# Another order of the input blocks in a convolution mixer, the pooled product behind the first taps, and 12 instead of 13 taps on TensorE

## The edit

The units are projected in the order 2, 4, 0, 1, 3, 5, so that the first two groups' values and gates come first and the pooled features third and fourth. The stream of weights follows the same order. TensorE takes the pooled product after its taps of group 0 instead of ahead of all taps, and has 12 taps a group; VectorE has 19. VectorE takes 32 taps in the loop over the units, four behind each split of the last four units (24 before, in the last two units). Then come 18 taps (12 before), the low parts of the pooled product, and the remaining 26 (36 before). GpSimd waits for the pooled features at their new place.

```diff
-IN_ORDER = (0, 1, 2, 4, 3, 5)
+IN_ORDER = (2, 4, 0, 1, 3, 5)
...
-TE_TAPS = 13
+TE_TAPS = 12
+TAPS_BEFORE_POOL = 12
...
         project_tensor(k, "w_in_2", 6 * layer + u, 4 + q % 4, ("mix", layer) if q == 0 else None)
-    w = k.raw_unit("pool_w_2", layer, P, 4 * P)
-    k.pe.wait_ge(*k.landed(k.unit["pool_w_2", layer]))
-    k.pe.wait_ge(*k.mix_pool.at((layer, "dd")))
-    for g in range(4):
-        ins = mm(k, k.bank[g][:, 0:T], w[:, g * P:(g + 1) * P], t.dd[:, g, :], True, True)
-        ins.then_inc(*(k.mix_mm.step((layer, "pool", g)) if g < 3 else k.raw_taken.step(("pool_w_2", layer))))
     k.pe.wait_ge(*k.mix_pool.at((layer, "taps")))
...
         ins.then_inc(*k.mix_mm.step((layer, "taps", g)))
+        if g == 0:
+            pooled_tensor(k, t, layer)
...
+def pooled_tensor(k, t, layer):
+
+    w = k.raw_unit("pool_w_2", layer, P, 4 * P)
+    k.pe.wait_ge(*k.landed(k.unit["pool_w_2", layer]))
+    k.pe.wait_ge(*k.mix_pool.at((layer, "dd")))
+    for g in range(4):
+        ins = mm(k, k.bank[g][:, 0:T], w[:, g * P:(g + 1) * P], t.dd[:, g, :], True, True)
+        ins.then_inc(*(k.mix_mm.step((layer, "pool", g)) if g < 3 else k.raw_taken.step(("pool_w_2", layer))))
...
         split_lo(k, "w_in_2", 6 * layer + u, 0)
-        some(taps, 8 if q > 3 else 0)
+        some(taps, 4 if q > 1 else 0)
         split_lo(k, "w_in_2", 6 * layer + u, 1)
-        some(taps, 8 if q == 4 else 0)
+        some(taps, 4 if q > 1 else 0)
...
-    some(taps, 2 * (CONV_WIDTH - TE_TAPS) - 24)
+    some(taps, 2 * (CONV_WIDTH - TE_TAPS) - 32 + TAPS_BEFORE_POOL)
     split_lo(k, "pool_w_2", layer)
...
-    some(taps, 2 * (CONV_WIDTH - TE_TAPS))
+    some(taps, 2 * (CONV_WIDTH - TE_TAPS) - TAPS_BEFORE_POOL)
...
-    k.pool.wait_ge(*k.mix_act.at((layer, "in", 1)))
+    k.pool.wait_ge(*k.mix_act.at((layer, "in", IN_ORDER.index(1))))
```

## What the kernel has to compute

```python
u = x @ w_in[i]                         # 1024 -> 512 pooled + 512 value + 512 gate
y_pool = pool_mixer(u_pool, pool_w[i], pool_scale[i])
y_conv = conformer_conv(u_val, u_gate, ...)
mix = concatenate([y_pool, y_conv]) @ w_out[i]

def pool_mixer(u, w_grp, scale):        # 4 groups, windows 2, 4, 8, 16
    d = trailing_window_mean(u) - u
    return einsum('bsgc,gcd->bsgd', d, w_grp) * scale

def conformer_conv(a, gate, w_dw, b_dw, g_ln, b_ln, w_pw):
    v = a * sigmoid(gate)
    y = depthwise_conv(v, w_dw, width=31) + b_dw
    return silu(layer_norm(y, g_ln, b_ln)) @ w_pw
```

## Where the time went without the edit

| what | value |
|---|---|
| median time, three runs | 2728.96 us |
| profiled execution, its time | 2738.52 us |
| its span | 2737.0 us |
| granted TensorE clock over the span | 0.985 |
| TensorE busy | 2635.5 us (96%) |
| VectorE busy | 2068.2 us (76%) |
| ScalarE busy | 1614.9 us (59%) |
| GpSimd busy | 226.1 us (8%) |
| TensorE starts the first mixer's projections | at 1210.32 us |
| GpSimd's window sums in the first mixer | 1224.34 to 1238.75 us |
| first mixer's pooled product on TensorE | at 1246.44 us, 1.89 us |
| granted clock, 1622 to 1643 us (second mixer) | 0.92 |
| granted clock, 1275 to 1295 us (same stage, first mixer) | 1.00 |

### Profiler output for the unedited kernel

How to read it: one execution, slowest core, us unless ns; L and a number is a source line. 1 busy time by engine, 2 the same in 40 slices (tenths; PEclk the granted TensorE clock), 3 DMA queues, 4 the chain that set the end, 5 groups by cost and what they waited for, 6 DMA issues and landing times.

```text
span 2737.0 us, 43598 instructions
## 1 busy us (share of the span) xinstructions
PE 2635.5 (96%) x17668; PEld 2290.9 (84%) x17668; DVE 2068.2 (76%) x2973; ACT 1614.9 (59%) x2394; POOL 226.1 (8%) x229
## 2 busy tenths in 40 slices
PE   8999899999899999999999898999999999999997
PEld 7989789899787779998899896888888888888886
DVE  6667776776744557668655686999999999999995
ACT  5556455555332235543555535877787778778785
POOL 1102000000011117011600010000000000000000
PEclk9999999999999999999999999999999999999999
DMA  7553245455331125543355433999999999899992
GB/s 272 185 185 110 106 169 185 172 183 185 113 106 67 66 92 185 185 166 116 135 186 185 145 130 122 378 351 349 352 375 351 349 351 366 335 364 363 352 375 82
DMA packets 84605, 604.91 MB, mean 221 GB/s; under 512 B 9400, under 2 KB 9528, under 8 KB 12016
## 3 DMA queue, kind: packets, MB, share of 16 engines
q1 hardware_dynamic: 82016, 594.05, 58.9%
q10 hardware_dynamic: 2032, 4.85, 0.5%
q0 software_dynamic: 352, 3.15, 0.3%
HBM read 600.96 MB, written 1.05 MB: 220 GB/s over the span
## 4 chain that ended last, share of the span: by engine, by line
PE 88%; DVE 9%; ACT 2%; issue 1%; DMA 1%; ACTq 0%; DVEq 0%
PE bank L428 86%; DVE arena L2266 2%; DVE weights_lo L418 2%; PE bank L2856 1%; DVE arena L1200 1%; ACT weights_hi L410 1%; DVE rstd L479 1%; DMA x_T<-in_x 0%; DVE x_T L734 0%; DVE arena L2289 0%; DVE arena L555 0%; DVE arena L1202 0%; ACT x_T L546 0%; DVE arena L2980 0%; PE bank L1869 0%
## 5 line engine op out<-in xcount | busy, mean ns | idle before, releaser
L418 DVE TENSOR_TENSOR weights_lo<-raw_weights,weights_hi 128x1024 fp32r<-128x1024 f32 x816 | 1004.1, 1249 | 389.5 <-ACT weights_hi L410 383.9
L410 ACT CAST weights_hi<-raw_weights 128x1024 fp32r<-128x1024 f32 x816 | 849.5, 1050 | 333.4 <-PE bank L428 319.1
L428 PE MATMUL bank<-source,weights_hi 128*128 128x512 f32 (+1 forms) x3040 | 876.7, 356 | 43.0 <-DVE weights_lo L418 18.2
L428 PE MATMUL bank<-source,weights_lo 128*128 128x256 f32 x2400 | 682.2, 284 | 0.0
L428 PEld LDWEIGHTS bank<-source,weights_hi 128*128 128x128 f32 x3040 | 541.8, 194 | 130.6 <-issue 28.0
L428 PEld LDWEIGHTS bank<-source,weights_lo 128*128 128x128 f32 x2400 | 463.2, 193 | 0.1
L418 DVE TENSOR_TENSOR weights_lo<-arena,weights_hi 128x1024 fp32r<-128x1024 f32 x278 | 336.5, 1225 | 32.0 <-ACT weights_hi L410 28.5
L410 ACT CAST weights_hi<-arena 128x1024 fp32r<-128x1024 f32 x278 | 292.2, 1053 | 56.5 <-PE bank L428 40.3
L428 PE MATMUL bank<-weights_hi,source 128*128 128x512 f32 (+1 forms) x1024 | 309.6, 386 | 3.4 <-issue 2.8
L428 PE MATMUL bank<-hidden_hi,weights_hi 128*128 128x256 f32 x912 | 258.3, 283 | 0.0
L428 PE MATMUL bank<-hidden_lo,weights_hi 128*128 128x256 f32 x912 | 258.1, 283 | 0.0
(11 more groups left out here) (317 smaller groups left out, 3387.0 us busy)
## 6 DMA issues: line engine op xcount, KB each, us to landing
raw_weights<-in_exp_in SPq DMA_DIRECT2D x134, 1024.0 KB, 5.4
arena<-in_exp_in SPq DMA_DIRECT2D x90, 1024.0 KB, 5.4
raw_weights<-in_exp_w SPq DMA_DIRECT2D x67, 1024.0 KB, 5.3
arena<-in_exp_w SPq DMA_DIRECT2D x45, 1024.0 KB, 5.6
raw_weights<-in_ffn_w_down SPq DMA_DIRECT2D x44, 1024.0 KB, 5.0
raw_weights<-in_ffn_w_up SPq DMA_DIRECT2D x43, 1024.0 KB, 5.0
raw_weights<-in_ffn_w_gate SPq DMA_DIRECT2D x42, 1024.0 KB, 4.9
raw_weights<-in_dense_w SPq DMA_DIRECT2D x33, 1024.0 KB, 4.9
```

Of the source, the lines that this page charges most:

```text
L410: k.act.copy(k.weights(j)[0], raw_half(k, j)).then_inc(k.w_hi_ready, 1)
L418: k.dve.tensor_tensor(lo, raw_half(k, j), hi.bitcast(F32), ALU.subtract).then_inc(k.w_ready, 1)
L428: return k.pe.matmul(dst, lhsT, rhs, start=start, stop=stop, skip_group_check=shared)
```

## A guess before measuring

The prediction took TensorE's wait for VectorE's addition ahead of the mean to bound both mixers. A gain of 2.6 us a mixer, 5.2 for both, plus 1 us from slow matmuls gave 2722.8 us, between 2718.5 and 2727.5.

## Measured

New time over old: 1.0024, so close to no change.

The changed kernel took 2742.8 us, the median of 8 runs (2735.59 to 2744.28); the kernel before took 2732.32 us, the median of 8 runs (2727.89 to 2737.46), of which three are those of the table above. The ratio on record is 1.0024 with a 95% interval of 1.0013 to 1.0036, so the change makes the kernel 6.6 us slower (3.6 to 9.8). The two medians lie further apart, 10.5 us; against the 24 later runs of the kernel before (median 2734.59 us) it would be 8.2 us. So the direction is clear, and the size is known to a few microseconds only.

A forecast was written before the change was run, and what follows sets the result against it.

The forecast's parts named there:

- What bounds the mixer: Ahead of the mean in both mixers: TensorE idles 1.89 us for VectorE's addition; only that and TensorE's earlier work count.
- VectorE's gain from the new order: Taps moved into VectorE's waiting time ahead of the last gate: VectorE ends near 1272.3 against 1275.0, 2.6 us a mixer.
- What stands behind the product: VectorE's work after the last value-gate product: 44 taps, two splits and the low parts, ending near 1272.3 us.
- the collision: GpSimd's window sums against VectorE: a split took 2.15 us, two products 3.28 us; the sums would now run against taps.
- The tap moved to VectorE: In each mixer VectorE gets four more taps at 0.4 us, so 1.6 us.
- TensorE's saving: Ahead of the mean in each mixer: four taps fewer save TensorE 1.74 us, if the moved pooled product finds its data.
- The clock's share: Matmuls behind the wait: eight took 2.72 us, eight later ones 1.89; a shorter wait may give back 1 us.
- The rival that was named: GpSimd and VectorE slow each other over 14 us; pooled differences late, VectorE ends 2 us later: 2734 us; slower 0.06.
- The pooled product behind the first taps: On TensorE in each mixer: the moved eight matmuls must find their data; slack for the pooled differences only 1.5 us.

## Review

### Why the prediction was wrong

- **What bounds the mixer was read rightly.** In each mixer TensorE waits, ahead of the layer norm's mean, for VectorE to add its taps to TensorE's. Only VectorE's date counts, and TensorE's four taps fewer can't help while it waits.

- **The step that failed is VectorE's gain from the new order.** The prediction put the product of value and gate for the last two groups at the end of GpSimd's last subtraction, near 1250 us, and so had VectorE through 2.6 us earlier in each mixer, with 12 taps on TensorE. VectorE was through 1.1 us later instead: from ScalarE's sigmoid for the last gate to the addition it is 28.45 us before and 29.52 after. What stands behind the product was right, 21.3 us forecast and 21.0 measured (1253.75 to 1274.79), and the subtraction was even early: it ended 38.4 us after the mixer's first matmul (1247.36), and the forecast had 39.7. But the product was not next in line. When the subtraction ended, VectorE had just finished eight taps and still had two splits and eight more taps ahead of the product, 5.4 us of work. The product ended 44.8 us after the mixer's first matmul, where the forecast had about 41 (1251 against 1210.3).

- **The main cause is VectorE running against GpSimd.** The new order starts GpSimd's window sums just before the last 16 of the taps that were to be free. In the changed kernel the first eight of them took 9.8 us beside the sums, and the other eight, behind the sums, 3.2 us. With the sums replaced by one memset the same first eight took 3.25 us, the addition came 6.5 us sooner (23.02 us after the last gate), and TensorE's wait was gone. With those 16 taps put behind the last product instead, the addition came only 1.4 us later, though they are 6.3 us of work. The prediction had seen the collision, on a 1.2 us split that took 2.15 and a pair of products that took 3.28, but it charged the taps nothing for it. Beside nine GpSimd instructions VectorE got nine done, long or short: a tap of 0.4 us took 0.96 beside a mean of 0.92 and 2.60 beside the subtraction of 2.44. The Trainium skill gives a reason on its page "SBUF — State Buffer": by the section "Who interferes with whom", a VectorE instruction with two inputs in SBUF contends with a GpSimd instruction that reads SBUF, not with one that only writes it, and by the section "Summary: rules for kernel authors" the second of such a pair to issue is fully blocked until the first is through. This case agrees in both halves: the taps read two tiles and lost 6.6 us in eight beside the sums, each ending about 0.3 us behind a GpSimd instruction, and four taps of which two ran during the 0.95 us memset took their usual 1.67 us.

- **The tap moved to VectorE turned what was left into a loss.** Four more taps are 1.6 us for VectorE, as forecast: with 13 taps a group on TensorE and the rest of the change kept, the addition comes 27.91 us after the last gate, and with 12 it is 29.52. So the rest of the change (order, placing of the taps and of the pooled product) is worth 0.54 us a mixer, with 1.4 us of wait left, and that kernel took 2732.69 us beside 2734.59 of before (interval of the ratio 0.9977 to 1.0). The tap alone, in the old order, costs 9.3 us (4.9 to 13.7).

- **TensorE's saving became idle time.** TensorE's wait ahead of the mean grew to 4.7 us. These are the old 1.9, the 1.7 that its four taps fewer leave free, and the 1.1 by which the addition is later.

- **The clock's share had the wrong sign.** The prediction took 1 us off for slow matmuls given back behind a shorter wait. The wait grew, and so did the time of the 136 matmuls behind it. At best they took 18.24 us, at a granted clock of 1.00, the 2.4 GHz level. They took that in both mixers behind a wait of 1.4 us (13 taps, the rest of the change kept); in one mixer of two behind 1.9 us (before; 19.78 in the other); and in none of two behind 4.7 us (changed; 20.83 and 19.71, with a granted clock of 0.87 from 1275 to 1297 us, so part of it at the 1.2 GHz level). Waits of 5.2 us (12 taps in the old order) and 6.1 us (the 16 taps put behind) left 20.4 to 21.1. Each of these is one profiled execution.

- **The sum.** The forecast was 6.2 us faster: 2.6 in each of two mixers and 1 for the clock. Measured were 6.6 us slower (3.6 to 9.8). The addition later by 1.08 us in two mixers makes 2.2 us. Slow matmuls behind the wait add 40.54 - 38.02 = 2.5 us in the two profiled executions. Together that is 4.7 us, within the interval; the rest wasn't looked for. How much of the clock's loss falls in each execution varies, and two profiles don't give its mean. In these two the first mixer, up to the end of the 136 matmuls, is 3.7 us longer after the change (87.14 beside 83.47 us), and the second 0.2 us shorter (85.99 beside 86.17), because its first 192 matmuls took 24.77 us, and 25.94 before. The rest of the program came out 3.8 us shorter in this pair, without a part in the change.

- **The rival that was named came true in part.** The prediction gave slower a chance of 0.06, by the pooled differences coming later than TensorE's first 12 taps and VectorE ending 2 us later. The first did not happen: the differences were there at 1247.36 us, 2.9 us ahead of the pooled product (1250.25). VectorE did end later, by 1.1 us.

- **The pooled product behind the first taps cost nothing.** It ran without a wait in 1.89 us, as before. That its new place helped isn't shown; putting it back alone wasn't tried.

### What to carry to other kernels

Work moved into an engine's idle time is worth what it takes there, not what it takes elsewhere: look at what else the change puts into the same time, above all GpSimd instructions beside short VectorE instructions that read two tiles. In this kernel each of those took about as long as the GpSimd instruction beside it. Before moving work from one engine to another, see which of the two the other waits for; here the waiting engine gave work to the one that it waited for. And a longer wait of TensorE can cost more than its length, through the matmuls behind it: here 20.83 instead of 18.24 us in the first mixer.

### What the runs showed of the hardware

VectorE and GpSimd took turns by whole instructions, and each was held up by the other. Eight taps went from 3.2 us to 9.8 beside GpSimd. One of GpSimd's means took 0.73 us while VectorE did next to nothing (before, at 1233.10), 0.92 beside taps and 1.61 beside a split that had begun 0.6 us ahead of it:

```profile
1230.92 1.60 DVE L418 TENSOR_TENSOR weights_lo<-raw_weights,weights_hi 128x1024 fp32r<-128x1024 f32 x1 [1.20 <-ACT weights_hi L410]
1231.52 1.61 POOL L2365 TENSOR_TENSOR arena<-arena 128x256 f32<-128x256 f32 x1
```

So what an engine loses goes by the length of the other's instruction. GpSimd's nine were busy 14.0 us beside splits and products (before) and 12.5 us beside one split and eight short taps (after).
